# Decay levels that stream only query columns, and projection units moved across the two ends of the phase and of the recurrence

### What does this kernel compute?

```python
def gla_chunk(S0, q, k, v, la):
    C = q.shape[1]
    b = jnp.cumsum(la, axis=1)
    causal = jnp.tril(jnp.ones((C, C), dtype=bool))
    diff = b[:, :, None] - b[:, None, :]
    decay = jnp.exp(jnp.where(causal[None, :, :, None, None], diff, -jnp.inf))
    A = jnp.einsum('bthk,bshk,btshk->bhts', q, k, decay)
    o = (jnp.einsum('bthk,bhkv->bthv', q * jnp.exp(b), S0)
         + jnp.einsum('bhts,bshv->bthv', A, v))
    bC = b[:, -1]
    S1 = (jnp.exp(bC)[..., None] * S0
          + jnp.einsum('bshk,bshv->bhkv', k * jnp.exp(bC[:, None] - b), v))
    return S1, o
```

### What was edited?

- A level's product takes X as the stationary operand as before, but only X's query halves as the moving one (64 of a head's 128 columns), and the masked copy covers these columns alone.
- The first two units of `proj1b` are computed at the end of the phase ahead of it.
- In `plan`, the first decay step begins after the third unit, the transposes of the decayed keys stand at the seventh product of a tile and not the fifth (the sample tile's stay), and two places lose their unit, so that one more stands at the phase's end. The store of the last unit is waited for in the next phase.
- A, the decayed queries and the decayed keys of the second tile are loaded early too, where it was the first tile's alone.
- The first two units of `out1` are computed in the recurrence's phase; the high and low part of their weights are made there, on ScalarE and GpSimd.
- Tiles of SBUF and banks of PSUM are shared anew for this.

```diff
...
-    def add_first_raw(self):
-        self.raw0 = self.sb("w_raw0", [P, KB, CW])
-    def add_weights(self, first_raw=False):
+    def add_first(self, raw0, lo0):
+        self.raw0, self.hi0, self.lo0 = raw0, self.sb("w_hi0", [P, KB, CW], F32R), lo0
+    def add_weights(self, first_raw=False, split=False):
         sb = self.sb
         self.raw = TwoSlots(self.raw0, sb("w_raw1", [P, KB, CW])) if first_raw else sb("w_raw", [P, 2, KB, CW])
-        self.whi, self.wlo = sb("w_hi", [P, 2, KB, CW], F32R), sb("w_lo", [P, 2, KB, CW], F32R)
+        if split:
+            self.whi, self.wlo = (TwoSlots(z, sb(f"w_{what}1", [P, KB, CW], F32R)) for z, what in ((self.hi0, "hi"), (self.lo0, "lo")))
+        else:
+            self.whi, self.wlo = sb("w_hi", [P, 2, KB, CW], F32R), sb("w_lo", [P, 2, KB, CW], F32R)
...
-        gm = Gemm(b, sh, chunks, True, slot0, banks=banks)
+        gm = Gemm(b, sh, chunks, True, slot0, banks=banks, pre=2, last_slot=last_slot)
...
-        unit(), step("z", 0), unit(), step("log", 0), step("sums", 0)
-        prepare(0, 3), unit(), prepare(1, 3), prepare(2, 2), unit()
+        unit(), unit(), unit(), step("z", 0), step("log", 0), step("sums", 0)
+        prepare(0, 3), unit(), prepare(1, 3), prepare(2, 2)
...
-                if x == 4:
+                if x == (6 if t < NT_P else 4):
                     step("turn", t)
                 if t + 1 < NT and x in (2, 3, 4):
                     step({2: "z", 3: "log", 4: "sums"}[x], t + 1)
                 step("product", t, i)
-                unit()
+                if (t, x) not in ((3, 0), (5, 0)):
+                    unit()
...
+                        sp.wait_ge(stored[1], 16)
...
-                    for tile, src in zip(early, (A_d, qe_d, kdT_d, v)):
-                        sp.dma_start(tile[:, :], src[0:P, :]).then_inc(early_in, 16)
+                    for tiles, src in zip(early, (A_d, qe_d, kdT_d, v)):
+                        for t, tile in enumerate(tiles):
+                            sp.dma_start(tile, src[t * P:(t + 1) * P, :]).then_inc(early_in, 16)
...
-                        gm.pe_unit(pe, t)
+                        if t["i"] >= gm.pre:
+                            gm.pe_unit(pe, t)
...
                             if i == NL:
-                                lhs, rhs = k[:, t % 2, hd, :], q[:, t % 2, hd, :]
+                                out, lhs, rhs = G[:, m % 2, cols], k[:, t % 2, hd, :], q[:, t % 2, hd, :]
                             else:
-                                lhs = rhs = X[:, lev_no[t, i] % XR, cols]
-                            mm = pe.matmul(G[:, m % 2, cols], lhs, rhs, start=True, stop=True)
+                                w = LEVELS[i]
+                                lhs = X[:, lev_no[t, i] % XR, cols]
+                                rhs = halves(lhs, w)[:, :, 1, :]
+                                out = G[:, m % 2, hd * P // 2:(hd + 1) * P // 2].rearrange("p (n w) -> p n w", w=w)
+                            mm = pe.matmul(out, lhs, rhs, start=True, stop=True)
                         mm.then_inc(g_done, 1)
...
-                        mk = mask[:, i, :].unsqueeze(1).broadcast_to([P, GH, P])
-                        g, dst = (z.rearrange("p (h n) -> p h n", h=GH) for z in (G[:, m % 2, :], A[:, t % 2, :]))
                         if i == NL:
+                            mk = mask[:, i, :].unsqueeze(1).broadcast_to([P, GH, P])
+                            g, dst = (z.rearrange("p (h n) -> p h n", h=GH) for z in (G[:, m % 2, :], A[:, t % 2, :]))
                             if t >= 2:
                                 dve.wait_ge(A_stored[t % 2], 16 * (t // 2))
                             dve.tensor_tensor(dst, g, mk, ALU.mult).then_inc(g_out, 1)
                         else:
                             dve.wait_ge(g_out, m)
+                            w = LEVELS[i]
+                            mk = halves(mask[:, i, :], w)[:, :, 1, :].unsqueeze(1).broadcast_to([P, GH, P // (2 * w), w])
+                            g = G[:, m % 2, 0:HW // 2].rearrange("p (h n w) -> p h n w", h=GH, w=w)
+                            dst = A[:, t % 2, :].rearrange("p (h n two w) -> p h n two w", h=GH, two=2, w=w)[:, :, :, 1, :]
                             dve.copy_predicated(dst, mk.bitcast(U32), g).then_inc(g_out, 1)
...
-        A, qe, kdT, vt = (TwoSlots(tile, *(b.sb(f"{what}{r}", [P, n]) for r in range(1, R)))
-                          for tile, what, n in zip(early, ("A", "qe", "kdT", "v"), (HW, HW, HW, D)))
+        A, qe, kdT, vt = (TwoSlots(*tiles, *(b.sb(f"{what}{r}", [P, n]) for r in range(len(tiles), R)))
+                          for tiles, what, n in zip(early, ("A", "qe", "kdT", "v"), (HW, HW, HW, D)))
+        b.sems.append(g_stored[0])
...
-                    if i > 0 and t < NT_P:
+                    if i > 1 and t < NT_P:
                         sp.dma_start(kdT[:, x, :], kdT_d[rw, :]).then_inc(att_in[x], 16)
-                    for dst, src in ((A, A_d), (qe, qe_d)) if i > 0 else ():
+                    for dst, src in ((A, A_d), (qe, qe_d)) if i > 1 else ():
                         sp.dma_start(dst[:, x, :], src[rw, :]).then_inc(att_in[x], 16)
...
+                    if t == NT_P:
+                        sp.wait_ge(*g_stored)
                     sp.dma_start(gt[:, x, :], g[rw, :]).then_inc(g_in[x], 16)
...
+                    if i == NT - 2:
+                        pool.wait_ge(next_hi, 1)
+                        pool.wait_ge(o_done, ST_PLACE[5] + 1)
+                        pool.tensor_tensor(sh.lo0, sh.raw0[:, :, :], sh.hi0[:, :, :].bitcast(F32), ALU.subtract).then_inc(next_lo, 1)
...
+                def next_unit(t):
+                    n = 0
+                    for k in range(KB):
+                        for a, c in TERMS:
+                            mm = pe.matmul(dS[:, 2 * t:2 * t + 1, :], (sh.xhi, sh.xlo)[c][:, k, t * P:(t + 1) * P],
+                                           (sh.hi0, sh.lo0)[a][:, k, :], start=(n == 0), stop=(n == len(TERMS) * KB - 1))
+                            n += 1
+                    mm.then_inc(next_done, 1)
+                pe.wait_ge(next_lo, 1)
+                pe.wait_ge(S_done, GH * len(gain_no))
+                nxt.wait_ready(pe, 2)
+                next_unit(0)
                 nxt.pe_transpose(pe, NT - 1)
+                next_unit(1)
...
+                    if i == NT - 3:
+                        act.wait_ge(next_in, 16)
+                        act.activation(sh.hi0[:, :, :], sh.raw0[:, :, :], ACT.Copy).then_inc(next_hi, 1)
...
+                dve.wait_ge(next_done, 2)
...
-                mlp_phase(nc, "mlp0", sh, h, ffn_w_up[0], ffn_w_down[0], norm_mix[1], next_w=first[0]["w"], banks=acc3, pre=2)
+                mlp_phase(nc, "mlp0", sh, h, ffn_w_up[0], ffn_w_down[0], norm_mix[1], next_w=first[0]["w"], banks=ring[:3], pre=2)
                 gemm_phase(nc, "proj1a", sh, first, preset=True, next_w=rest[0]["w"],
-                           spill=[(tile_of(hd)(t), h[:, t, :]) for t in range(NT)], banks=ring, pre=2)
+                           spill=[(tile_of(hd)(t), h[:, t, :]) for t in range(NT)],
+                           banks=[*ring[:2], None, ring[2]], pre=2, follow="N")
+            early_0 = ctx.enter_context(nc.sbuf_tensor("early_0", [P, 3 * HK + D], F32, side="right"))
+            early_1 = ctx.enter_context(nc.sbuf_tensor("early_1", [P, 3 * HK], F32, side="right"))
+            gg_last = ctx.enter_context(nc.sbuf_tensor("gg_last", [P, CW], F32, side="right"))
+            early = [[z[:, i * HK:(i + 1) * HK] for z in (early_0, early_1)] for i in range(3)] + [[early_0[:, 3 * HK:]]]
+            g_last, n_rest1 = nc.alloc_semaphore("g_last_stored"), NT * len(rest)
             project_and_level_phase(nc, "proj1b", sh, rest, len(first) % 2, gq, gk, ga, b_w_a2[0], b_b_a[0],
-                                    masks, starts, ends, A_d, qe_d, kdT_d, gv, early, ring)
-        spare.close()
+                                    masks, starts, ends, A_d, qe_d, kdT_d, gv, early, [ring[2], *ring[:2], None],
+                                    (gg_last, g_last, (n_rest1 - 1) % Gemm.NB))
...
         sh = Shared(nc, ctx, "end", ident, weights=False)
-        sh.add_first_raw()
+        sh.add_first(spare_w[:, :].rearrange("p (k c) -> p k c", k=KB),
+                     early_0[:, 0:KB * CW].rearrange("p (k c) -> p k c", k=KB).bitcast(F32R))
+        acc_e = ctx.enter_context(nc.psum_tensor("acc_e", [P, 2, 512], F32))
         state_phase(nc, "state", sh, A_d, qe_d, kdT_d, gv, gg, ends, b_norm[0], state_gla[0], stream_of,
-                    gla_prompt[0, 0], gla_sample[0], b_w_o[0][:, 0:CW], early)
-        sh.add_weights(first_raw=True)
+                    gla_prompt[0, 0], gla_sample[0], b_w_o[0][:, 0:CW], early,
+                    acc_e[:, :, :].rearrange("p b (h n) -> p (b h) n", n=DV), (g_last, 16 * ((n_rest1 - 1) // Gemm.NB + 1)))
+        sh.add_weights(first_raw=True, split=True)
```

(31 more changed lines are left out.)

### What does the profiler show before the change?

The page is one execution under the profiler, slowest core; times in us unless marked ns, Lnnn a source line. Parts: engine busy times, 40 slices in busy tenths (PEclk is TensorE's granted clock), DMA queues, the critical chain, the costliest instruction groups (busy, mean ns, idle before and its releaser), DMA issues. The chain is left out here.

```text
span 3012.6 us, 44796 instructions
## 1 busy us (share of the span) xinstructions
PE 2908.1 (97%) x17447; PEld 2647.6 (88%) x17447; DVE 1513.5 (50%) x2569; ACT 995.3 (33%) x1797; POOL 699.1 (23%) x406
## 2 busy tenths in 40 slices
PE   8999899999999999999999999988999999999998
PEld 8889877679999999999989899976999898989897
DVE  4489799842544444444461356546163434344445
ACT  3376578761321211112130244433132121212122
POOL 2221111112211111111121355544221111121211
PEclk9999999999999999999999999998999999999999
DMA  4422612342111101010104233265220101011111
GB/s 144 109 71 69 166 38 43 64 151 73 65 45 39 54 29 56 28 56 28 56 1 163 94 102 122 66 232 207 74 69 28 56 28 56 29 54 41 43 42 63
DMA packets 196023, 222.38 MB, mean 74 GB/s; under 512 B 27745, under 2 KB 172065, under 8 KB 195890
## 3 DMA queue, kind: packets, MB, share of 16 engines
q1 hardware_dynamic: 155490, 156.61, 17.0%
q10 hardware_dynamic: 40400, 63.97, 6.5%
HBM read 170.58 MB, written 49.95 MB: 73 GB/s over the span
## 5 line engine op out<-in xcount | busy, mean ns | idle before, releaser
L901 DVE TENSOR_TENSOR h<-mlp_dn_acc,h 128x512 f32<-128x512 f32 x576 | 397.3, 691 | 339.2 <-PE mlp_dn_acc L856 339.2
L890 DVE TENSOR_TENSOR mlp_sq<-mlp_relu 128x384 f32<-128x384 f32 x192 | 168.1, 875 | 536.6 <-ACT mlp_relu L777 536.6
L777 ACT ACTIVATE mlp_relu<-acc 128x384 f32<-128x384 f32 x192 | 94.4, 492 | 555.2 <-PE acc L841 538.2
L841 PE MATMUL acc<-mid_xT_hi,mid_w_hi 128*128 128x384 f32 x752 | 251.4, 334 | 0.6 <-PEq L559 0.6
L841 PE MATMUL acc<-end_xT_hi,end_w_hi 128*128 128x384 f32 x752 | 251.4, 334 | 0.6 <-PEq L559 0.6
L841 PE MATMUL acc<-mid_xT_hi,mid_w_lo 128*128 128x384 f32 x752 | 251.4, 334 | 0.0
L841 PE MATMUL acc<-end_xT_hi,end_w_lo 128*128 128x384 f32 x752 | 251.4, 334 | 0.0
L841 PE MATMUL acc<-mid_xT_lo,mid_w_hi 128*128 128x384 f32 x752 | 251.3, 334 | 0.0
L841 PE MATMUL acc<-end_xT_lo,end_w_hi 128*128 128x384 f32 x752 | 251.3, 334 | 0.0
L856 PE MATMUL mlp_dn_acc<-mid_w_hi,mlp_hid_hi 128*128 128x512 f32 x576 | 224.6, 390 | 0.0
L856 PE MATMUL mlp_dn_acc<-mid_w_lo,mlp_hid_hi 128*128 128x512 f32 x576 | 224.5, 390 | 0.0
(11 more groups left out here) (375 smaller groups left out, 7132.2 us busy)
## 6 DMA issues: line engine op xcount, KB each, us to landing
spare_w<-in_ffn_w_up ACTq DMA_DIRECT2D x15, 1024.0 KB, 5.4
mid_w_raw<-in_ffn_w_down ACTq DMA_DIRECT2D x15, 1024.0 KB, 4.9
end_w_raw<-in_ffn_w_up ACTq DMA_DIRECT2D x15, 1024.0 KB, 5.3
end_w_raw<-in_ffn_w_down ACTq DMA_DIRECT2D x15, 1024.0 KB, 5.0
proj_w_raw<-in_a_w_in SPq DMA_DIRECT2D x8, 1024.0 KB, 6.2
mid_w_raw<-in_b_w_in SPq DMA_DIRECT2D x6, 1024.0 KB, 5.9
spare_w<-in_b_w_in SPq DMA_DIRECT2D x5, 1024.0 KB, 7.9
hd<-h SPq DMA_DIRECT2D x9, 512.0 KB, 9.4
```

The costliest lines, as they stand in the source:

```text
L777: act.activation(relu[:, u % 2, :], up_acc[:, u % 3, 0:GW], ACT.Relu).then_inc(relu_done, 1)
L841: mm = pe.matmul(up_acc[:, u % 3, 0:GW], w_up_s[a][:, k, j * P:(j + 1) * P], x_s[c][:, k, g * GW:(g + 1) * GW], start=(n == 0), stop=(n == ...
L890: dve.tensor_tensor(sq[:, u % 2, :], relu[:, u % 2, :], relu[:, u % 2, :], ALU.mult)\
L901: dve.tensor_tensor(cols, dn_acc[:, v % 3, :], cols, ALU.add).then_inc(added, 1)
```

### What were the times without the change?

| | |
|---|---|
| median of 3 runs | 3016.78 us (3016.19 to 3019.65) |
| the profiled execution, its own time | 3014.38 us |
| its span in the profile | 3012.6 us |
| TensorE (PE) busy | 2908.1 us, 97% of the span |
| VectorE (DVE) busy | 1513.5 us, 50% |
| ScalarE (ACT) busy | 995.3 us, 33% |
| GpSimd (POOL) busy | 699.1 us, 23% |
| granted TensorE clock, mean | 0.989 of full |

### What did the forecast say?

The prediction took TensorE, busy 97% of the span, to bound every stage touched. Its terms, 7.5 + 3.9 + 1.5 + 2.5 + 8 = 23 us gained, gave 2994 us, between 2975 and 3007.

### What happened to the run time?

New time over old: 0.9966, so close to no change.

The kernel after takes 3006.91 us, median of 9 runs (3004.41 to 3010.52), against 3017.97 us (9 runs, 3015.91 to 3020.99) for the kernel before: ratio 0.9966, 95% interval 0.9957 to 0.9975. That is faster by 11 us, where 23 were forecast. The profiled execution took 3006.82 us.

A forecast was written before the change was run, and what follows sets the result against it.

The forecast's parts named there:

- Start of the decay phase: At the decay phase's start, two units fill TensorE's 4.1 us wait, but engine chain sets first level product: 1.5 us gained.
- Later transposes: In the decay phase, transposing decayed keys two products later gives GpSimd two more projection units of time: 7.5 us gained.
- End of the decay phase: At the decay phase's end, two units follow the last product and cover the stores: of 4.9 us, 3.9 gained.
- Recurrence with two tiles at hand: In the recurrence, two tiles lie ready: of 4.1 us of issue waits, 2.5 us gained.
- End of the recurrence: At the recurrence's end, two units fill waits of 3.1 and 4.0 us, and the last eight transposes shorten: 8 us gained.
- Halved columns: In the level products, halving the moving columns gains nothing on TensorE, as loading the stationary side seems to set the pace.
- rival that 64 columns halve a pass: In 60 level products, eight passes save 0.05 us each: 24 us more, near 2970 us; chance 15%.
- the strongest way to no gain: In the decay phase, GpSimd's 4.6 us subtraction and later transposes delay VectorE and level operands: about 3018 us; no separate chance.

### Why the prediction had the direction right and the gain twice too large

The kernel became faster, 3017.97 to 3006.91 us, in two places. The transposes of the decayed keys stand two products later, and TensorE's 7.5 us of waits for these keys vanished; with the transposes put back alone the kernel took 3018.17 us, as much as before. And the end of the recurrence became 8.6 us shorter. The gain is 11 us and not 23 mainly because of two costs that the forecast didn't have: a 7.4 us wait at the start of the decay phase, 5.5 of it for a table of masks (with the tables loaded a phase earlier the kernel took 2999.04 us, 7.9 less), and a slower last MLP, whose weights' low part had been given another place in SBUF (4.7 us; with that part placed beside the high part its matmuls took their old time, and the kernel 3001.82 us). The two mends weren't run together. Term by term, the traces miss of the forecast 5.9 us between the first level product and the recurrence, 4.8 in the last MLP, 2.5 at the phase's start and 1.2 in the recurrence, and have 0.6 more than forecast at its end.

- **Start of the decay phase: the step that failed.** The prediction took 1.5 us for filling the 4.1 us wait at the phase's start with two units, since "the chain of ScalarE, VectorE and GpSimd sets that product's time". The 4.1 us did fall to 0.5. But the first level product was set by a DMA: VectorE's first operation waited for 512 KB of masks until 1708.92 us, while ScalarE's result lay ready at 1703.34. With two units less ahead of it TensorE stood 7.4 us, then had half its clock for 6 us. From the first matmul of the phase ahead to the first level product it took 1.0 us longer, not 1.5 less, and the half clock cost about 3 more behind it. The kernel before had lost nearly as much at half clock, at the phase's start (0.50 at 1691 to 1697 us); the forecast priced neither. The trace of before had the sign of the DMA: the same VectorE operation was released by the masks after 16.76 us idle, 1.2 us behind ScalarE's result, so that nothing behind it could come earlier than the masks, however early ScalarE was; TensorE waited only 0.59 us there, with two units more ahead. With the tables loaded a phase earlier TensorE waits 1.8 us, so the chain of the engines is then the limit that was forecast, though at another size: the stretch is 4.4 us shorter than in the kernel before.
- **Nothing forecast behind the recurrence's end: a missing term.** `early_0` is named in the diff as the low part's new place, and that was counted as free. 2286 steps between the last MLP's up matmuls took 396.9 us before and 401.6 after, with equal shapes and counts. A 32-byte shift of that tile gave 1.8 us back, the place beside the high part all.
- **Later transposes, 7.5 us: right for these waits.** They went, and the GpSimd subtraction (4.6 us) moved some of it to the level operands, as feared (the longest such wait, 2.0 us, comes right behind one), but only in waits of 2.0 us and less: 4.4 us in four, the first product's aside, where before had 1.5. Before had also 3 us at half clock behind its longest wait for the keys (0.50 at 1926 to 1929 us). With all this, the half clock behind the first product and the next point, the stretch from the first level product to the recurrence gave 5.5 us, where 11.4 were forecast.
- **End of the decay phase, 3.9 us: 2.7.** The wait fell from 4.9 to 2.15, not to 1.
- **Recurrence with two tiles at hand, 2.5 us: 1.3.** The issue waits ahead of the state's products fell by 2.8 us, but waits for VectorE took their place: the first tile's output transposes waited 3.5 us for its gated output, where before had 0.65.
- **End of the recurrence, 8 us: 8.6, in part by luck.** Two units fill the idle time, the last eight transposes take 1.09 us and not 1.97, and `out1` starts after 0.5 us, not 4.0. But TensorE had half its clock there before (0.50 at 2090 to 2099 us, with 5.0 us of work), and this loss went too; the forecast priced it in the transposes alone. After, the sample tile ahead of it ran longer at half clock (0.50 at 2038.4 to 2044 us, where before had it for 3 us), which took part of that back.
- **Halved columns, nothing: right.** With all 128 columns moving the kernel took 3007.32 us, no difference, and a product of eight passes occupied 0.81 us up to the next matmul either way. The Trainium skill, "TensorE: Matmul & The Clock Gate", section "LDWEIGHTS (loading the stationary operand)", says that a load's time goes with the stationary operand's columns, by its formula an estimated 107 ns for 128; the trace's 0.11 us between passes agrees. The rival that 64 columns halve a pass, which gave near 2970 us, falls with it. VectorE's copy did shorten, from a median of 754 to 452 ns, but none of TensorE's waits is for it.

The rival called "the strongest way to no gain", that GpSimd's subtraction and the later transposes hold up the level operands, was real but small (2.9 us more of waits on those operands).

What stays open: why that place of the weights costs time. The high address, the neighbours, or what else reads memory meanwhile weren't told apart. The trace after has one sign: the steps behind the low part average 175.0 ns at every second block of the inner dimension and 178.3 to 179.1 ns at the blocks between, so the loss repeats with the block from unit to unit.

### What carries over to other kernels?

When work is taken from the front of a phase, ask of the first operation behind it every engine's first wait, and what released it: here a 0.59 us wait on TensorE stood behind a VectorE operation that a table of constants released, and became 7.4 us. A wait for constants at the head of an engine's program holds up operations that don't use them; load them a phase earlier. And when a tile of a hot loop gets a new address, compare the pace of that loop's matmuls in both traces, however far it lies from the change.

### What did the runs show of the hardware?

- TensorE's pace depended on where a stationary operand lay in SBUF. With the up weights' low part at byte 210912 the three steps of a block (the last one behind the low part) took 174.4, 175.8 and 176.9 ns on average, at 134016 173.9, 173.4 and 173.6; at 210880 (32 bytes lower) the sum over the MLP was 399.8 us, between 401.6 and 396.9. The Trainium skill, "SBUF — State Buffer", section "SBUF: two separate sides", says that on the engines' side only the port pair that GpSimd and VectorE share contends, and that TensorE waits for nobody. By that, no other engine's access would have slowed these matmuls. They did slow by 1.2% with the place of one operand, and whether another access had part in it no run here shows.
- 512 KB of masks landed 9.7 us after their issue behind a 1 MB load, and 8.4 us after it when issued ahead of that load: the order in the queue gained 1.3 us of it.
- In the 7.4 us wait the granted clock fell to half, 1.2 GHz (0.50 at 1710 to 1714 us, with no matmul), and stayed there for 6 us of work (0.50 at 1714 to 1720 us, 1.00 from 1720). After the 7.9 us wait that the early transposes cause it was 0.50 too (1894 to 1897 us). Behind the 1.84 us wait that is left with the tables loaded a phase earlier it still fell, to 0.70 and 0.73 on average at 1708 to 1711 and 1711 to 1714 us.
